# Experts of a routed layer: rows gathered and turned in quarters per block of 32, by VectorE and ScalarE, instead of in quads of 128 by TensorE

## The chip, the core and the metric

One core of one Trainium2 chip runs the whole kernel, one launch, everything in float32. The time is device microseconds of one execution. Changes are judged by the median of several runs.

## What is computed

The reference is one layer of a backbone with a mixer in front and a mixture of experts behind. Only the experts matter here. 1024 tokens of width 1024 are routed, each to two of 32 experts, and each expert is a SwiGLU network of width 512:

```python
def routed_experts(t, expert, gate, w_gate, w_up, w_down):
    ...
    buf = jnp.zeros((n_blocks * EXPERT_BLOCK, d), t.dtype).at[dest].set(t[tok_s])
    ...
    def block_ffn(args):
        xb, e = args
        return (jax.nn.silu(xb @ w_gate[e]) * (xb @ w_up[e])) @ w_down[e]
    ...
    y = yb.reshape(n_blocks * EXPERT_BLOCK, d)[dest] * g_s[:, None]
    return jnp.zeros((n_tok, d), y.dtype).at[tok_s].add(y)
```

The input t of the experts is the normalized stream, scaled by (1 + scale) and shifted by a vector over the width.

## The kernel before

The assignments of tokens to experts are sorted by expert into blocks of 32 rows (SUB), and each block belongs to one expert. Four blocks (SUBS) are a quad, 128 rows. In the profiled run there are 78 blocks of 22 experts. Weights of an expert are three matrices of 2 MB. They are loaded by the queue of SyncE (SPq) into three raw slots for gate and up (raw_hidden) and two for down (raw_down), and copied from there, gate and up by VectorE into now_hidden in eight pieces (copy_hidden), down by ScalarE into now_down in four (copy_down). A raw slot is free for a new load once it is copied.

The function routing works out which token stands in which row. TensorE sums one-hot matrices (row_hot, part_hot) into a table of token numbers, VectorE turns it into integers (tok), and GpSimd gathers the first rows by them from the normalized stream (xn2, named xn in the profile) into the tiles i_x. When the plan is ready (semaphore routed), the engines go on to the function experts.

There each engine runs the same list of blocks (the helper blocks, unrolled, q for the quad, s for the block in it, b = 4q + s), in an order that is written out by hand and held together by semaphores:

- GpSimd gathers a quad, 128 rows of 4 KB, two quads ahead (gather).
- TensorE turns a quad of x in eight 128x128 transposes (turn_x, line 2739) into two banks of PSUM, once in four blocks. For each block it then does hidden(b + 1) (line 2747, 32 matmuls over eight pieces of the width and four groups of columns) and down(b) (line 2759, 16 matmuls).
- ScalarE scales and shifts the turned quad on its way from PSUM to i_xm (shape, line 2793, 8 activations of 128x128 per quad, spread as 3, 3 and 2 over three blocks), applies Silu (gate, line 2803), copies down weights where the expert changes (line 2810), and issues the four stores of a finished quad (line 2825).
- VectorE copies gate and up weights where the expert changes (line 2849), multiplies the two halves of hidden and turns the product in 32x32 blocks (mix, lines 2865 and 2869), and scales the result (keep_y, line 2861).

TensorE's down(b) waits for mix(b), one hidden earlier in its own order, so that there is a whole hidden between the end of a block's hidden and the need for its mix. The last function, combine, gathers the results by token and normalizes them.

Of the kernel before, what the change touches and what calls it, by code (L numbers as in the profile page):

```python
# [20 lines left out]
P = 128  # L21
D = 1024
# [20 lines left out]
COUNT = 96  # L43
SMALL = COUNT + P
# [2316 lines left out]

def routing(m, block):
# [9 lines left out]
    tok = m.keep["tok"] = m.sb("tok", [P, QUADS + 2], I32)  # L2372
# [5 lines left out]
    xg = m.keep["xg"] = [m.sb(f"i_x{u}", [P, D]) for u in range(2)]  # L2378
    gathered = m.keep["gathered"] = [m.sem(f"i_gathered{u}", lasting=True) for u in range(2)]
# [24 lines left out]
    part_hot, row_hot = m.sb("r_part_hot", [P, PICKS, QUADS], F32R), m.sb("r_row_hot", [P, PICKS, P], F32R)  # L2404
    is_part = m.sb("r_is_part", [P, PICKS, QUADS])
# [20 lines left out]
    @block.gpsimd  # L2426
    def _(pool):
        pool.wait_ge(token_ready, 1)
        for u in range(2):
            pool.indirect_dma_start(out=xg[u][:, :], out_offset=None, in_=d["xn2"],  # L2430
                                    in_offset=bass.IndirectOffsetOnAxis(ap=tok[:, u:u + 1], axis=0)).then_inc(gathered[u], 16)

    @block.vector
    def _(dve):
# [72 lines left out]
        def each_pick(ap, n):  # L2507
            return ap.unsqueeze(2).to_broadcast([P, PICKS, n])

        nearest(part_of[:, :], flat_row, 1.0 / P, 0.5 / P - 0.5)  # L2510
        link(stt(in_part[:, :], part_of[:, :], -float(P), flat_row, ALU.mult, ALU.add))
        link(tt(is_part[:, :, :], each_pick(part_of[:, :], QUADS),
                small[:, COUNT:COUNT + QUADS].unsqueeze(1).to_broadcast([P, PICKS, QUADS]), ALU.is_equal))
        for j in range(2):
            here = slice(j * TL, (j + 1) * TL)
            tt(part_hot[:, here, :], is_part[:, here, :], ids[:, :].unsqueeze(2).to_broadcast([P, TL, QUADS]), ALU.mult)
            tt(row_hot[:, here, :], in_part[:, here].unsqueeze(2).to_broadcast([P, TL, P]),
               small[:, COUNT:COUNT + P].unsqueeze(1).to_broadcast([P, TL, P]), ALU.is_equal).then_inc(picked, 1)

        nc.vector.memset(tok[:, QUADS:], 0)  # L2520
# [16 lines left out]
        cp(tok[:, 0:QUADS], m.bank(2, QUADS)).then_inc(token_ready, 1)  # L2537
# [21 lines left out]
    def _(pe):  # L2559
# [34 lines left out]
def experts(m, block):  # L2594
# [19 lines left out]
    xm = [m.sb(f"i_xm{u}", [P, KD, P]) for u in U2]  # L2614
    rep_g, run_mod, mod_ready = m.keep["rep_g"], m.keep["run_mod"], m.sem("i_mod_ready")
    routed, gate_loaded, first_kept = m.keep["routed"], m.keep["gate_loaded"], m.sem("i_first_kept")
# [5 lines left out]
    x_turned = [m.sem(f"i_x_turned{u}") for u in U2]  # L2622
    x_kept = [m.sem(f"i_x_kept{u}") for u in U2]
# [4 lines left out]
    X_PARTS = ((0, 3), (3, 6), (6, 8), (8, 8))  # L2628
# [44 lines left out]
    def run_columns(x, k):  # L2673

        return x[:, :].rearrange("t (a p r) -> t a r p", p=P, r=RUN)[:, k // RUN, k % RUN, :]
# [46 lines left out]
    @block.gpsimd  # L2722
    def _(pool):
        def gather(q, i, u):
            pool.wait_ge(x_turned[u], i)
            pool.indirect_dma_start(out=xg[u][:, :], out_offset=None, in_=d["xn2"],  # L2726
                                    in_offset=bass.IndirectOffsetOnAxis(ap=tok[:, q:q + 1], axis=0)).then_inc(gathered[u], 16)

        pool.wait_ge(routed, 1)
        nc.gpsimd.memset(nothing[:, :], 0.0).then_inc(nothing_ready, 1)  # L2730
        blocks(pool, start=lambda q, i, u: gather(q + 2, i + 1, u))
# [372 lines left out]
```

## Time and profile before

| | |
|---|---|
| median of 3 runs | 1712.03 us (1709.75 to 1712.45) |
| span of the profiled execution | 1710.9 us |
| TensorE busy, whole span | 1513.6 us, 88% |
| VectorE, ScalarE, GpSimd busy | 928.0, 691.7, 209.5 us |
| experts, first to last matmul of hidden | 1188.8 to 1645.9 us |
| routing's last part ahead of it | from 1169 us |
| mean granted clock of TensorE | 0.948 |

The profiled execution has no time of its own beside its span; the span is 1.1 us below the median of the runs, so that a sum made against it holds for the median too. Times in rows are microseconds from the start of the span. In a timeline row the first number is the start, the second the time from the start of the first instruction to the end of the last one of the row. What stands in brackets is the idle time of the engine before it and what ended it. A float32 matmul counts as two instructions, so that a block's hidden is x64 and its down x32.

### The profile page before, as it was taken

Reading aid. Unit: us, or ns where it says so; the run is one execution under the profiler, and the core shown is the slowest. Engines: PE = TensorE matmul, PEld = TensorE weight load, DVE = VectorE, ACT = ScalarE, POOL = GpSimd, SP = SyncE. Lnnn points to the kernel's source line nnn. Section 1 sums busy time; section 2 is a strip of 40 time slices with the busy share of each in tenths; the row PEclk is TensorE's granted clock in tenths of the full one; section 3 lists DMA queues with packets and bytes.
Section 4 is the critical chain, followed back from the end, with each engine's and each line's share of the span. In section 5 each row is a group of like instructions: output and inputs, shape, how many; then the busy total and the mean of one; then the engine's idle time right before and its main releaser. Section 6 shows DMA issues by size and latency. Waiting matters only on the chain. (4 is left out here: it accounts for less than half of the span.)

```text
span 1710.9 us, 47254 instructions
## 1 busy us (share of the span) xinstructions
PE 1513.6 (88%) x19436; PEld 1110.0 (65%) x19436; DVE 928.0 (54%) x1855; ACT 691.7 (40%) x1585; POOL 209.5 (12%) x274
## 2 busy tenths in 40 slices
PE   4799998999968899977999979873999999999868
PEld 2588886779857788864666667762555555555433
DVE  5798752331125556649999846666151543545416
ACT  5544431012334455435777724432142423443321
POOL 0000101000034535404000000000000000000014
PEclk9899999999977999999999989885999999999989
DMA  9312315551133344231011033316849589999976
GB/s 363 115 62 90 114 62 205 175 165 39 59 114 109 115 127 127 84 104 50 26 54 34 13 121 148 136 76 265 354 136 409 222 324 413 400 401 418 409 251 251
DMA packets 115267, 305.34 MB, mean 178 GB/s; under 512 B 11010, under 2 KB 57682, under 8 KB 106074
## 3 DMA queue, kind: packets, MB, share of 16 engines
q1 hardware_dynamic: 93178, 244.95, 37.8%
q0 software_dynamic: 10336, 46.67, 7.8%
q10 hardware_dynamic: 11520, 10.49, 2.0%
q8 instruction: 161, 2.64, 0.6%
q14 instruction: 72, 0.59, 0.1%
HBM read 256.41 MB, written 45.67 MB: 177 GB/s over the span
## 5 line engine op out<-in xcount | busy, mean ns | idle before, releaser
L2747 PE MATMUL psum<-now_hidden,i_xm 128*32 128x256 f32 x4992 | 291.0, 385 | 9.8 <-DVE now_hidden L2849 6.4
L2747 PEld LDWEIGHTS psum<-now_hidden,i_xm 128*32 128x32 f32 x4992 | 160.0, 111 | 132.0 <-issue 27.6
L2759 PE MATMUL psum<-now_down,i_hT 128*32 128x256 f32 x2464 | 147.7, 379 | 5.8 <-ACT now_down L2810 5.8
L2865 DVE TENSOR_TENSOR i_h<-i_silu,psum 128x128 f32<-128x128 f32 x78 | 22.2, 285 | 219.6 <-ACT i_silu L2803 219.6
L2793 ACT ACTIVATE i_xm<-psum,run_mod 128x128 f32<-128x128 f32 x163 | 63.3, 457 | 152.1 <-issue 125.7
L2759 PEld LDWEIGHTS psum<-now_down,i_hT 128*32 128x32 f32 x2464 | 81.4, 110 | 58.9 <-ACT now_down L2810 9.2
L2849 DVE COPY now_hidden<-raw_hidden 128x1024 f32 x168 | 104.4, 693 | 21.2 <-DMA raw_hidden<-in_w_up 11.9
L124 PE MATMUL psum<-hT_head,wm_head 128*128 128x512 f32 (+1 forms) x256 | 96.6, 377 | 11.8 <-DVE hT_rest L415 7.5
L1918 PE MATMUL psum<-dkT,f_qT 64*128 64x512 f32 (+1 forms) x384 | 90.7, 580 | 18.4 <-ACT f_E L1968 15.9
L1968 ACT ACTIVATE f_E<-psum,f_mx 128x1280 f32<-128x1280 f32 (+2 forms) x96 | 92.8, 971 | 19.9 <-DVE f_mx L2029 19.1
L124 PE MATMUL psum<-hT_head,wm_rest 128*128 128x512 f32 (+1 forms) x256 | 94.6, 369 | 0.0
L124 PE MATMUL psum<-hT_rest,wm_head 128*128 128x512 f32 (+1 forms) x256 | 94.6, 369 | 0.0
L1940 PE MATMUL psum<-dv,f_AT 128*128 128x128 f32 x640 | 84.7, 281 | 4.7 <-DVE f_o L2049 4.7
L2810 ACT ACTIVATE now_down<-raw_down 128x1024 f32 x84 | 82.0, 1054 | 12.7 <-DMA raw_down<-in_w_down 8.0
L2803 ACT ACTIVATE i_silu<-psum 128x128 f32<-128x128 f32 x78 | 21.7, 278 | 152.7 <-PE psum L2747 151.7
L1940 PEld LDWEIGHTS psum<-dv,f_AT 128*128 128x128 f32 x640 | 78.6, 196 | 6.4 <-DVE f_o L2049 6.4
L124 PE MATMUL psum<-wt_rest,hT_head 128*128 128x512 f32 x208 | 82.1, 395 | 0.0
L1499 ACT ACTIVATE e_pc<-psum 128x128 f32<-128x128 f32 x100 | 26.4, 284 | 127.5 <-PE psum L1359 126.5
L1974 ACT ACTIVATE f_AT<-psum 128x512 f32<-128x512 f32 (+1 forms) x96 | 50.5, 526 | 66.8 <-PE psum L1930 66.8
L662 DVE SCALAR_TENSOR_TENSOR conv<-padded,cw,conv 128x1282 f32<-128x1282 f32 x48 | 74.6, 1554 | 1.7
L2284 PE MATMUL psum<-w_out_head,g_yT 128*128 128x512 f32 x128 | 57.3, 448 | 15.6 <-ACT g_yT L1799 11.6
L2726 POOL DMA_INDIRECT i_x<-xn,tok x20 | 18.9, 945 | 418.3 <-PE psum L2739 418.3
(378 smaller groups left out, 3049.7 us busy)
## 6 DMA issues: line engine op xcount, KB each, us to landing
raw_hidden<-in_w_gate SPq DMA_DIRECT2D x22, 2048.0 KB, 25.0
raw_hidden<-in_w_up SPq DMA_DIRECT2D x22, 2048.0 KB, 29.5
raw_down<-in_w_down SPq DMA_DIRECT2D x22, 2048.0 KB, 19.9
wa_late<-in_w_ada POOLq DMA_DIRECT2D x16, 1024.0 KB, 6.9
yb<-i_y ACTq DMA_DIRECT2D x80, 128.0 KB, 11.5
wa<-in_w_ada SPq DMA_DIRECT2D x8, 1024.0 KB, 13.7
wt<-in_w_in SPq DMA_DIRECT2D x4, 2048.0 KB, 8.8
wm<-in_w_in SPq DMA_DIRECT2D x12, 512.0 KB, 3.8
```

The lines of the kernel that those rows point to most:

```text
L124: last = nc.tensor.matmul(out, a, b, start=(first and n == 0), stop=(final and n == 2))
L662: ins = nc.vector.scalar_tensor_tensor(y, padded[u][:, j:j + wide], cw[:, c * CONV + j:c * CONV + j + 1], y, ALU.mult, ALU.add)
L1918: last = nc.tensor.matmul(scores(c, key, key + w), qT[t % 2][rows, h, :], dkT[rows, h, key:key + w], start=True, stop=True)
L1940: last = nc.tensor.matmul(m.bank(7, P, h * P), AT[n % 2][:, t, :], dv[:, t, h * P:(h + 1) * P], start=(t == 0), stop=(t == TT - 1))
L1968: nc.scalar.activation(E[n % 2][c][:, a:z], scores(c, a, z), ACT.Exp, bias=mx[n % 2][c][:, 2:3], scale=SC, accum_out=rs[n % 2][c][:, part: ...
L1974: nc.scalar.activation(AT[n % 2][:, t0:t0 + w, :].rearrange("p t n -> p (t n)"), m.bank(6, w * P), ACT.Copy).then_inc(kept[g], 1)
L2284: nc.tensor.matmul(m.bank(2 + c), yT[t % 2][:, k, :], w[:, k, here], start=(k == 0 and n == 0), stop=False)
L2747: last = nc.tensor.matmul(by_blocks(hidden_bank(s)[j * SUB:(j + 1) * SUB, :]), xm[u][:, k, s * SUB:(s + 1) * SUB], columns_of(now["hidden" ...
L2759: last = nc.tensor.matmul(down_bank(s)[j * SUB:(j + 1) * SUB, :], hT[s % 2][:, k * SUB:(k + 1) * SUB], now["down"][:, k, j * WIDE:(j + 1) ...
L2793: last = nc.scalar.activation(xm[u][:, k, :], m.bank(k // 4)[:, k % 4 * P:(k % 4 + 1) * P], ACT.Identity, scale=run_mod[:, 1, k:k + 1], bi ...
L2810: nc.scalar.activation(now["down"][:, k, :], down_slot(place, k), ACT.Copy).then_inc(copied["down"], 1)
L2849: nc.vector.tensor_copy(now["hidden"][:, :, k, :], loaded[:, :, k, :]).then_inc(copied["hidden"], 1)
```

## The change

Each block of 32 rows is gathered by itself. The gather reads quarters of rows: partition 32a + t of the tile holds quarter a of the row of token t, so that a tile is 128 partitions of 256 elements, 1 KB each. VectorE turns it in 32x32 blocks, which puts the width on the partitions and the 32 tokens on the columns, in the tile i_xt. ScalarE scales and shifts that into i_xm, in eight activations of 128x32 for each block. Four tiles of each kind are in a ring, and the turn and the scaling run three blocks ahead (AHEAD). TensorE's turn_x and ScalarE's shape are gone, and with them their two banks. In routing the table of tokens has 96 columns, one for each block, and is made four times, once for each group of 32 partitions; its operands are float32 now, not the rounded fp32r.

```diff
-    for n in range(PICKS): ...
-            last = nc.tensor.matmul(m.bank(2, QUADS), row_hot[:, n, :], part_hot[:, n, :], start=(n == 0), stop=(n == PICKS - 1))
+            for a in range(SUBS):
+                last = nc.tensor.matmul(m.bank(2, BLOCKS)[a * SUB:(a + 1) * SUB, :], row_hot[:, n, :], part_hot[:, n, :], start=(n == 0), stop=(n == PICKS - 1),
+                                        tile_position=(0, a * SUB))
...
-        cp(tok[:, 0:QUADS], m.bank(2, QUADS)).then_inc(token_ready, 1)
+        ts(tok[:, 0:BLOCKS], m.bank(2, BLOCKS), float(SUBS), small[:, QUARTER:QUARTER + 1], ALU.mult, ALU.add).then_inc(token_ready, 1)
...
 GpSimd
-            pool.wait_ge(x_turned[u], i)
-            pool.indirect_dma_start(out=xg[u][:, :], out_offset=None, in_=d["xn2"], ...
+            pool.wait_ge(x_turned, b - RING + 1)
+            pool.indirect_dma_start(out=xg[b % RING][:, :], out_offset=None, in_=quarters(d["xn2"]), ...
...
 TensorE
-        def turn_x(i, u):
-            pe.wait_ge(gathered[u], 16 * i + 16)
-            pe.wait_ge(x_kept[1 - u], i + u)
-            for k in range(KD):
-                last = nc.tensor.transpose(m.bank(k // 4)[:, k % 4 * P:(k % 4 + 1) * P], run_columns(xg[u], k), ident)
-            last.then_inc(x_turned[u], 1)
...
-            if r == 0:
-                pe.wait_ge(x_kept[v], i + u + 1)
+            pe.wait_ge(x_kept, b + 2)
             pe.wait_ge(mixed, b)
...
 ScalarE
-            if X_PARTS[s][0] < X_PARTS[s][1]:
-                shape(i + u, 1 - u, X_PARTS[s])
             gate(b + 1, (s + 1) % SUBS)
             with act.If(here < after):
                 copy_down(here + 1, b)
+            modulate(b + AHEAD)
...
+        def modulate(b):
+            act.wait_ge(x_turned, b + 1)
+            if b >= RING:
+                act.wait_ge(used["hidden"], (b - RING + 1) * KD)
+            for k in range(KD):
+                last = nc.scalar.activation(xm[b % RING][:, k, :], xt[b % 2][:, k, :], ACT.Identity,
                                             scale=run_mod[:, 1, k:k + 1], bias=run_mod[:, 0, k:k + 1])
+            last.then_inc(x_kept, 1)
...
 VectorE
+        def turn_x(b):
+            dve.wait_ge(gathered[b % RING], 16 * (b // RING) + 16)
+            if b >= 2:
+                dve.wait_ge(x_kept, b - 1)
+            nc.vector.transpose(xt[b % 2][:, :, :], run_columns(xg[b % RING])).then_inc(x_turned, 1)
...
             mix(b + 1, (s + 1) % SUBS)
             keep_y(b, i, u, s)
+            turn_x(b + AHEAD)
```

ScalarE's program at the end of a quad, before. The rows of ISA and REGISTER are waits, loads of registers and the like; the names i_xm and i_y are the tiles of scaled x and of results.

```order
L2825 DMA yb<-i_y_15270 32x4x256 x4
L2654 TENSOR_LOAD ranks
L2654 ISA x2
L2654 TENSOR_LOAD ranks
L2654 ISA x2
L2793 ACTIVATE i_xm_15278<-psum,run_mod 128x128 x3
L2803 ACTIVATE i_silu<-psum 128x128
L2818 COMPARE_AND_BRANCH
```

And now, at such a place, from the end of a copy of down weights (line 2812) on.

```order
L2812 ACTIVATE now_down<-raw_down 128x1024
L2818 UNCONDITIONAL_BRANCH
L2798 ACTIVATE i_xm_15334<-i_xt_15330,run_mod 128x32 x8
L2826 DMA yb<-i_y_15322 32x4x256 x4
L2663 TENSOR_LOAD ranks
L2663 ISA x2
L2663 TENSOR_LOAD ranks
L2663 ISA x2
L2805 ACTIVATE i_silu<-psum 128x128
L2818 COMPARE_AND_BRANCH
```

The eight activations stand between a block's Silu and copies and the next block's Silu, ahead of the stores, and in every block.

VectorE's program now, from the end of one copy of gate and up weights on to the next block (i_x is the gathered tile).

```order
L2853 COPY now_hidden<-raw_hidden 128x2x512
L2887 UNCONDITIONAL_BRANCH
L2663 TENSOR_LOAD ranks
L2663 ISA x2
L2680 ISA x3
L2869 TENSOR_TENSOR i_h_15326<-i_silu,psum 128x128
L2873 STREAM_TRANSPOSE i_hT_15328<-i_h_15326 128x128
L2865 TENSOR_TENSOR i_y_15323<-psum,rep_g 128x256
L2880 STREAM_TRANSPOSE i_xt_15331<-i_x_14944 128x256
L2887 COMPARE_AND_BRANCH
```

The transpose of line 2880 is new, behind the mix and the result of each block, and nothing else of this list has moved.

## Rows read from the trace of the kernel before

**Rows 1.** Windows: busy time (count) of PE, PEld, DVE, ACT, POOL, clock, DMA share, GB/s
```profile
1160.00:1180.00 20.00, 5.45 (x22) 4.22 (x22) 17.04 (x78) 0.21 (x1) 1.80 (x2) 0.50 0.49 193
...
1240.00:1260.00 20.00, 19.89 (x352) 11.91 (x355) 5.45 (x14) 3.85 (x11) 0.94 (x1) 1.00 0.22 56
...
1400.00:1420.00 20.00, 19.96 (x352) 11.65 (x348) 14.48 (x30) 11.68 (x20) 0.95 (x1) 1.00 0.66 222
1420.00:1440.00 20.00, 18.03 (x320) 10.54 (x311) 3.07 (x9) 7.07 (x15) 0.94 (x1) 1.00 1.01 417
...
1460.00:1465.00 5.00, 4.90 (x92) 3.13 (x96) 2.27 (x7) 3.95 (x7) 0.00 (x0) 1.00 0.76 261
...
1600.00:1620.00 20.00, 19.71 (x348) 11.90 (x344) 7.76 (x17) 8.85 (x16) 0.94 (x1) 1.00 1.01 412
```

**Rows 2.** Timeline, the end of one quad and the start of the next
```profile
1309.43 1.16 PE L2739 MATMUL psum<-mask,i_x 128*128 128x128 f32 x8
...
1310.02 2.59 ACTq L2825 DMA_DIRECT2D yb<-i_y  x4
...
1310.52 3.66 PE L2747 MATMUL psum<-now_hidden,i_xm 128*32 128x256 f32 x64
...
1313.85 1.16 ACT L2793 ACTIVATE i_xm<-psum,run_mod 128x128 f32<-128x128 f32 x3 [5.74 <-issue]
...
1315.84 3.66 PE L2747 MATMUL psum<-now_hidden,i_xm 128*32 128x256 f32 x64
```

**Rows 3.** Timeline, routing's end and the first block
```profile
1173.81 3.59 PE L2575 MATMUL psum<-r_part_hot,r_row_hot 128*128 128x24 f32 x16 [6.71 <-DVE r_row_hot L2517]
...
1177.44 0.18 DVE L2537 CAST tok<-psum 128x24 int32<-128x24 f32 x1
...
1186.18 1.94 PE L2739 MATMUL psum<-mask,i_x 128*128 128x128 f32 x8 [8.27 <-issue]
1188.23 2.90 ACT L2793 ACTIVATE i_xm<-psum,run_mod 128x128 f32<-128x128 f32 x8 [26.37 <-PE psum L2739]
...
1188.82 5.92 PE L2747 MATMUL psum<-now_hidden,i_xm 128*32 128x256 f32 x64 [0.70 <-ACT i_xm L2793]
```

**Rows 4.** Timeline, short activations from SBUF, elsewhere in the kernel
```profile
465.55 0.25 ACT L957 ACTIVATE G<-ggc 128x80 f32<-128x80 f32 x1
465.71 0.25 ACT L958 ACTIVATE G<-ge 128x80 f32<-128x80 f32 x1
...
575.49 2.49 ACT L1132 ACTIVATE e_dec<-e_rows,G 128x128 f32<-128x128 f32 x8
```

**Rows 5.** Groups by line and form: busy, mean ns, idle before
```profile
L2869 DVE STREAM_TRANSPOSE i_hT<-i_h 128x128 f32<-128x128 f32 x78 | 24.3, 312 | 2.8 <-DVE i_h L2865 0.2
```

**Rows 6.** Timeline, three changes of expert in a row
```profile
1257.08 3.66 PE L2747 MATMUL psum<-now_hidden,i_xm 128*32 128x256 f32 x64
...
1264.37 5.19 DVE L2849 COPY now_hidden<-raw_hidden 128x1024 f32 x8 [0.64 <-PE psum L2747]
...
1269.12 3.91 ACT L2810 ACTIVATE now_down<-raw_down 128x1024 f32 x4
...
1270.59 4.91 DVE L2849 COPY now_hidden<-raw_hidden 128x1024 f32 x8 [0.18 <-issue]
...
1281.05 3.90 ACT L2810 ACTIVATE now_down<-raw_down 128x1024 f32 x4 [2.06 <-DMA raw_down<-in_w_down]
...
1287.95 2.37 PE L2747 MATMUL psum<-now_hidden,i_xm 128*32 128x256 f32 x40
```

**Rows 7.** Timeline, waits for weights near the end
```profile
1590.74 6.35 PE L2747 MATMUL psum<-now_hidden,i_xm 128*32 128x256 f32 x64 [3.64 <-DVE now_hidden L2849]
...
1620.98 4.91 DVE L2849 COPY now_hidden<-raw_hidden 128x1024 f32 x8 [5.14 <-DMA raw_hidden<-in_w_up]
```

**Rows 8.** DMA queues, 1160 to 1660 us: packets, MB, share of 16 engines
```profile
q10 hardware_dynamic: 11520, 10.49, 6.7%
q0 software_dynamic: 3168, 11.54, 6.5%
```

More of the change, by code:

```diff
@@ L43 @@
 COUNT = 96
+QUARTER = 70
+AHEAD = 3
+RING = SUBS
 SMALL = COUNT + P
@@ L2371, in routing @@
     ranks = m.keep["ranks"] = m.sb("ranks", [P, RANKS], I32)
-    tok = m.keep["tok"] = m.sb("tok", [P, QUADS + 2], I32)
+    tok = m.keep["tok"] = m.sb("tok", [P, BLOCKS + AHEAD + RING], I32)
     raw = m.keep["raw"]
@@ L2428, in _ @@
         pool.wait_ge(token_ready, 1)
-        for u in range(2):
-            pool.indirect_dma_start(out=xg[u][:, :], out_offset=None, in_=d["xn2"],
+        for u in range(RING):
+            pool.indirect_dma_start(out=xg[u][:, :], out_offset=None, in_=quarters(d["xn2"]),
                                     in_offset=bass.IndirectOffsetOnAxis(ap=tok[:, u:u + 1], axis=0)).then_inc(gathered[u], 16)
@@ L2723, in _, with gather, body, hidden @@
     def _(pool):
-        def gather(q, i, u):
-            pool.wait_ge(x_turned[u], i)
-            pool.indirect_dma_start(out=xg[u][:, :], out_offset=None, in_=d["xn2"],
-                                    in_offset=bass.IndirectOffsetOnAxis(ap=tok[:, q:q + 1], axis=0)).then_inc(gathered[u], 16)
+        def gather(b):
+            pool.wait_ge(x_turned, b - RING + 1)
+            pool.indirect_dma_start(out=xg[b % RING][:, :], out_offset=None, in_=quarters(d["xn2"]),
+                                    in_offset=bass.IndirectOffsetOnAxis(ap=tok[:, b:b + 1], axis=0)).then_inc(gathered[b % RING], 16)
+        def body(q, i, u, s):
+            gather(q * SUBS + s + AHEAD + RING)
         pool.wait_ge(routed, 1)
+        for b in range(AHEAD):
+            gather(b + RING)
         nc.gpsimd.memset(nothing[:, :], 0.0).then_inc(nothing_ready, 1)
-        blocks(pool, start=lambda q, i, u: gather(q + 2, i + 1, u))
+        nb = blocks(pool, block=body)
+        for u in range(RING):
+            pool.wait_ge(gathered[u], ((nb + AHEAD + 2 * RING - 1 - u) >> 2) * 16)
     @block.tensor
     def _(pe):
-        def turn_x(i, u):
-            pe.wait_ge(gathered[u], 16 * i + 16)
-            pe.wait_ge(x_kept[1 - u], i + u)
-            for k in range(KD):
-                last = nc.tensor.transpose(m.bank(k // 4)[:, k % 4 * P:(k % 4 + 1) * P], run_columns(xg[u], k), ident)
-            last.then_inc(x_turned[u], 1)
-        def hidden(b, u, s, place, ks):
+        def hidden(b, s, place, ks):
             pe.wait_ge(copied["hidden"], place * KD + ks[-1] + 1)
@@ L2829, in _ @@
         act.wait_ge(mod_ready, 1)
-        shape(0, 0, (0, KD))
+        modulate(0)
         act.wait_ge(loads["down"][0], 16)
@@ L2833, in _ @@
             nc.scalar.activation(now["down"][:, k, :], raw["down"][:, 0, k, :], ACT.Copy).then_inc(copied["down"], 1)
+        modulate(1)
         gate(0, 0)
+        for b in range(2, AHEAD):
+            modulate(b)
         nq = (blocks(act, block=body, end=store) + (SUBS - 1)) >> 2
@@ L2893, in _ @@
         ahead = [after, look(2)]
+        turn_x(1)
         mix(0, 0)
+        for b in range(2, AHEAD):
+            turn_x(b)
         blocks(dve, block=body)
@@ L3054, in constants @@
     small[:, 69] = NORM_EPS
+    small[:, QUARTER] = i // SUB
     ids = (np.arange(P)[:, None] + P * np.arange(TL)[None, :]).astype(np.float32)
```

67 lines of the change are left out of this document (28 added, 39 removed).

## The prediction

> **What bounds the kernel now.** I read the 20 us windows first. Once the experts run, TensorE is busy for 19.9 of 20 us at a granted clock of 1.00 while the DMA engines are nearly idle (1240 to 1260) [rows 1]. This is a stretch that TensorE bounds. From 1420 on it is different: DMA share is 1.0 from the window at 1420 to the one at 1600 (the first and the last of ten stand there), at some 415 GB/s [rows 1]. In this second stretch both are full, and the transfers of weights set the pace: the last expert's gate and up weights land at 1621.0, and VectorE has waited 5.1 us for them [rows 7]. The window 1400 to 1420, with DMA at 0.66, is where the second stretch begins; in the timeline the first load of it is issued at about 1410. So what the change saves on TensorE before 1410 moves everything. What it saves between 1410 and 1621 is lost in longer waits for weights, except for gaps in the DMA stream. After 1621 it counts again.
>
> The timeline of one quad shows what TensorE pays for the turn: transposes start at 1309.43, the next hidden at 1310.52, so 1.09 us. A block without a turn takes 1315.84 - 1310.52 = 5.32 us, a quad 4 x 5.32 + 1.09 = 22.4 [rows 2]. TensorE's timeline has 21 such rows. The first is the one at 1186.18 [rows 3]. Of the 20 others ten start up to 1400, nine from 1425 to 1615, and one at 1641.
>
> **What is removed.** Ten turns before 1410, 10 x 1.09 = -10.9 us. Nine in the DMA stretch, 0. One behind it, -1.1.
>
> **What is added to ScalarE.** 8 activations of 128x32 from SBUF for each block, with a pointer for scale and one for bias. None of this size is in the trace. Those of 128x128 out of PSUM with both pointers follow each other in (2.90 - 0.46) / 7 = 0.35 us [rows 3]; e_dec, 128x128 from SBUF with one pointer, in (2.49 - 0.45) / 7 = 0.29 (the 0.46 and 0.45 are what a single one takes); two of 128x80 from SBUF without pointers in 0.16 [rows 4]. Bounds for one of ours are 0.13 and 0.35, thus 1.2 to 2.9 us for eight. I take 0.23, nearest to e_dec less its 96 columns more: 7 x 0.23 + 0.35 = 2.0 us per block, 8 us per quad, where the shape took some 3 (1.16 for three of its eight [rows 2]). ScalarE has the room: it is busy 3.9 of 20 us in a long run of one expert [rows 1].
> The Trainium skill (VectorE: DVE Perf Modes, "The TRN2 errata") says that instructions of ScalarE and VectorE with a source in SBUF pay a fixed extra latency each, and that many small tiles pay it each time. By its 224 cycles and 32 more at 1.2 GHz an estimate from that page is 0.21 us each, 1.7 us for eight. This speaks against cutting the quad's eight activations into 32.
>
> **What is added to VectorE.** One transpose of 128x256 per block. That of 128x128 takes 0.31 us [rows 5]; the new one lies between 0.31 and twice that, 0.62, and I take 0.45, nearer to the lower end as the fixed part of an instruction is paid once, with 0.05 to start it. Its input has a stride of eight elements, which may be why it would be at the upper end.
>
> **Does it stay hidden?** The new work closes a loop between two engines. ScalarE's Silu of block b+1 releases VectorE's mix (0.31 later, 0.63 long), then comes the result of block b (0.39), then the turn (0.50), then ScalarE's eight activations (0.06 + 2.0), and behind them in ScalarE's order the next Silu, with some 0.3 for the loads of registers. That is 4.2 us. Once in a quad the stores come between: 2.59 us to issue, and 1.24 until the next activation [rows 2], of which 0.3 is counted, so 3.5; I take 3.0, since loads of registers partly lie under the work. A quad of the loop is 4 x 4.2 + 3.0 = 19.8, TensorE's is 21.3. The Silu comes up to 3 us late behind the stores, and there is a hidden of 3.3 us and more between it and the need for its mix. So it is hidden in the long runs of one expert, with 1.5 us per quad to spare. Without that cover each microsecond of the loop costs one.
>
> It is not hidden where experts change block by block, which happens three times in a row around 1258, 1334 and 1396. There VectorE is the bound: from copy to copy 1270.59 - 1264.37 = 6.22 us against TensorE's 5.32 [rows 6]. The turn makes that 6.7, and with a gather of GpSimd for every block more of the copies will be the longer 5.2 instead of 4.9 [rows 6]. ScalarE's copy of down weights (3.9) is now followed by 2.0 instead of 1.2 us, and waits for the turn. Today such a run of three, from hidden at 1257.08 to hidden at 1287.95, takes 30.9 us for five blocks, that is 26.6 of work, 2.2 of two turns and 2.1 of waits [rows 6]. I make the waits after the change 1.7 behind VectorE, 0.9 behind ScalarE's copies and 1.0 for stores that fall in: 3.6. That is +1.5 for each of three runs, +4.5 (bounds 0 and +8).
>
> **Routing.** The picks go from 16 records of fp32r to 64 matmuls in float32, 128 records of 96 columns. TensorE's clock there is 0.50, its lower level, 1.2 GHz [rows 1]. At such a clock a record of 256 columns takes 5.92 / 64 = 0.093 us [rows 3], at full clock 3.66 / 64 = 0.057 [rows 2]. By columns alone a record of 96 is 0.035 at the lower clock; I take 0.045, since short records overlap less well, 5.8 us against 3.6, +2.2. Bounds are 0.035, +0.9, and 0.093, +8.3. The cast to tok comes right behind the picks today [rows 3], so that this goes fully to the first gather. That brings a quarter of the bytes: 8.7 us from tok at 1177.44 to the first transpose [rows 3] should shrink by 1. From landing to the first hidden it is 2.64 now (1186.18 to 1188.82), then 0.5 + 2.0 + 0.1, the same. Sum for the start +1.2 (0 to +7).
>
> **DMA.** The bytes of the gathers stay the same, the rows shrink from 4 KB to 1 KB. The gathers (q0) moved 11.54 MB at 6.5% of 500 us, 355 GB/s, the stores with rows of 1 KB (q10) 10.49 MB at 6.7%, 313 GB/s [rows 8]. In the second stretch some 40 blocks of 128 KB, 5.2 MB, cost 16.8 instead of 14.8 us: +2.0 (0 to +4). Against it, gaps of the DMA stream, where slots came free late, shrink, since TensorE arrives earlier at each change. The largest is in the 5 us from 1460, at 0.76, thus 1.2 us [rows 1], and two more have some 0.7 each: -1.5 of 2.5.
>
> **Sum.** -10.9 + 4.5 + 1.2 = -5.2 at the start of the second stretch, +0.5 in it, -1.1 + 1.1 behind it, the second because the last expert's wait will be longer. A wait of 3.64 us ahead of 1590.74 left hidden at 6.35 instead of 3.66 us [rows 2, 7]; this would cost 2.7 and may not come, and I take 1.1. In all -4.7, a span of 1706.2, and about 1707.3 for the median.
>
> **Rivals.**
> 1. The saving is given back wholly: the runs of three cost +8, or the picks are at their upper bound. -4.7 + 3.5 gives 1711, no difference. For it: three separate costs, each with a wide bound. Against: each must go near its end.
> 2. Slower: the loop of ScalarE and VectorE becomes the bound. It decides when eight activations take more than 2.4 us (the loop's quad is then 21.3) and loses against before from 2.7 on (22.4). At 2.9, the cost of the 128x128 form [rows 3], the quad is 23.4, +1.0 over before in each of ten quads, and with +4.5, +1.2 and +0.5 the time is 1728. For it: 0.35 is a measured row of the same two-pointer form. Against: e_dec at 0.29 with four times the columns.
> 3. The transfers do not bind in the second stretch as I read it, and TensorE's nine turns there count in part: the DMA stream has queued loads ahead, and TensorE is busy for 19.7 of 20 us even in the last of the ten windows [rows 1]. Half of 9.8 more gives 1702.
> The Trainium skill (DMA: Bandwidth & Descriptors, the table of its opening) puts the line rate at transfers of 512 B and more; by that the 1 KB rows would cost nothing and the sum would be 2.0 lower, 1705.3.
>
> **Chances.** Forecast (1703 to 1709.5) 0.45; rival 1 0.22; rival 2 0.18, with a spread from 1715 to 1735; rival 3 0.15. About 0.2% (3.4 us) is what a measurement can tell from no change, so faster means below 1708.6: most of the forecast and all of rival 3, 0.51. Same: rival 1 and the rest of the forecast, 0.28. Slower 0.21. The range leaves out the upper part of rival 2 and the lowest part of rival 3: 1698 to 1721.
>
> **What would show it.** No transposes on TensorE, and its quads in the long runs 21.3 us apart. The eight activations at about 2.0 us, the transpose at 0.45. VectorE's copies in a run of three 6.7 apart. Picks of 5.8 us, the first hidden at 1190. The first load of the second stretch issued at about 1405 instead of 1410, and the last copy of gate and up weights at about 1616.5 instead of 1621. I am wrong if ScalarE's eight take over 2.4, or if the last landing does not move with the start of the second stretch.

## The result and the profile after

The changed kernel takes 1715.05 us (median of 20 runs) against 1708.73 for the kernel before on the same chip. The ratio is 1.0034, 95% interval 1.0023 to 1.0044. By this ratio it is 5.8 us slower, where 4.7 us faster was forecast. One run of each kernel stood far above its others (2505.84 us before, 2224.01 after); the ratio is that of the fast runs. The profiled execution of the changed kernel has a span of 1715.9 us.

ScalarE and VectorE first, by groups of lines and forms, 1160 to 1660 us (busy, mean ns, idle before), and the DMA queue of the gathers in that stretch:

```profile
L2798 ACT ACTIVATE i_xm<-i_xt,run_mod 128x32 f32<-128x32 f32 x640 | 203.5, 401 | 163.7 <-DVE i_xt L2880 160.3 <-PE psum L2756 3.4
L2880 DVE STREAM_TRANSPOSE i_xt<-i_x 128x256 f32<-128x256 f32 x80 | 51.0, 637 | 5.3 <-DMA i_x<-xn,tok 5.3
...
q0 software_dynamic: 4032, 11.02, 6.0%
```

Windows that answer to [rows 1] (busy and count of PE, PEld, DVE, ACT, POOL, then clock, DMA share, GB/s):

```profile
1240.00:1260.00 20.00, 19.64 (x356) 11.38 (x352) 9.58 (x20) 10.12 (x33) 3.15 (x4) 1.00 0.19 53
...
1400.00:1420.00 20.00, 16.23 (x284) 8.65 (x276) 12.29 (x25) 17.27 (x33) 3.25 (x3) 1.00 0.68 258
...
1600.00:1620.00 20.00, 17.43 (x312) 9.95 (x304) 9.32 (x21) 13.69 (x38) 3.04 (x3) 1.00 1.01 409
```

In the long run (1240) TensorE is nearly as busy as before, 19.6 of 20 us instead of 19.9. At changes of expert (1400) ScalarE is busy for 17.3 of 20 us and TensorE for 16.2, where it was 20.0. From 1420 on the DMA share is 1.0 again.

The timeline has the eight activations of a block as one row of 2.54 us, so they follow each other in (2.54 - 0.40) / 7 = 0.31 us. VectorE's turn takes 0.64 us.

TensorE in a long run of one expert, the counterpart of [rows 2]:

```profile
1290.31 3.66 PE L2756 MATMUL psum<-now_hidden,i_xm 128*32 128x256 f32 x64
1293.78 1.92 PE L2768 MATMUL psum<-now_down,i_hT 128*32 128x256 f32 x32
1295.78 3.66 PE L2756 MATMUL psum<-now_hidden,i_xm 128*32 128x256 f32 x64
```

From hidden to hidden it is 5.47 us, where it was 5.32. The gap lies behind down, 2.00 instead of 1.84. Next come a part of a run of three changes, and whom TensorE waited for from 1180 to 1655 us (us in total, times, longest):

```profile
1269.55 1.93 PE L2768 MATMUL psum<-now_down,i_hT 128*32 128x256 f32 x32 [0.58 <-ACT now_down L2812]
1272.08 3.66 PE L2756 MATMUL psum<-now_hidden,i_xm 128*32 128x256 f32 x64 [0.59 <-ACT i_xm L2798]
1275.94 1.93 PE L2768 MATMUL psum<-now_down,i_hT 128*32 128x256 f32 x32 [0.20 <-ACT now_down L2812]
1278.45 3.66 PE L2756 MATMUL psum<-now_hidden,i_xm 128*32 128x256 f32 x64 [0.58 <-ACT i_xm L2798]
```

```profile
PE psum L2756 <- ACT i_xm L2798: 22.6, 20, 10.3
PE psum L2756 <- DVE now_hidden L2853: 10.6, 6, 5.3
PE psum L2768 <- ACT now_down L2812: 6.2, 11, 2.2
```

TensorE now waits for scaled blocks 20 times. Two of these waits, 10.3 and 2.3 us, are at the start, one of 0.79 stands behind stores, and the other 17, of 0.2 to 0.6 us, come at changes of expert, of which there are 21. Down of block b can start when ScalarE has copied its weights. The scaling of block b+2, which the hidden behind this down wants, stands behind the same copies in ScalarE's order. It takes 2.54 us, and the down only 1.92.

The routing's picks, the last landing and the hidden behind it, which answer to [rows 3, 7], and the end of the stage:

```profile
1169.94 5.10 PE L2584 MATMUL psum<-r_part_hot,r_row_hot 128*32 128x96 f32 x128 [6.64 <-DVE r_part_hot L2525]
...
1619.90 2.50 DVE L2853 COPY now_hidden<-raw_hidden 128x1024 f32 x4 [5.89 <-DMA raw_hidden<-in_w_up]
...
1622.46 4.99 PE L2756 MATMUL psum<-now_hidden,i_xm 128*32 128x256 f32 x64 [3.79 <-DVE now_hidden L2853]
...
1648.07 0.28 ACT L2805 ACTIVATE i_silu<-psum 128x128 f32<-128x128 f32 x1 [3.73 <-issue]
1648.93 0.39 DVE L2865 TENSOR_TENSOR i_y<-psum,rep_g 128x256 f32<-128x256 f32 x1
1649.89 0.72 ACT L2798 ACTIVATE i_xm<-i_xt,run_mod 128x32 f32<-128x32 f32 x2 [1.55 <-DVE i_xt L2880]
1650.13 0.95 POOL L2735 DMA_INDIRECT i_x<-xn,tok  x1 [7.15 <-DVE i_xt L2880]
...
1653.39 0.95 ACTq L2826 DMA_DIRECT2D yb<-i_y  x2
1662.76 0.23 DVE L2989 TENSOR_SCALAR j_by_alpha<-mask 128x128 f32<-128x128 f32 x1 [12.90 <-PEq L3042]
```

The outcome of the last block is there at 1648.93, and the combination starts 13.8 us later, at 1662.76. Meanwhile ScalarE scales and GpSimd gathers blocks that don't exist. In the kernel before it took 9.8 us (1648.06 to 1657.82).

The phases ahead of the experts vary by some us from execution to execution. So all times below count from one instruction of the routing that all kernels have (r_M from r_E on VectorE, at 1158.44 before and 1154.62 after). A block's time is the start of its hidden product, block 77 is the last. "Turnover" is from the last outcome on VectorE to the combination. "Plain" is the median from hidden to hidden over blocks 3 to 61, without blocks that hold a turn, and "excess" what these take in all over that median.

```
kernel                 b12    b38    b63   last landing  b77   combination turnover plain excess  ratio [95%]
before                 98.6  248.4  393.5  462.5  484.2   499.4    9.8   5.39   3.2
after                  99.6  247.0  392.7  465.3  487.3   508.1   13.8   5.48  14.4  1.0034 [1.0023, 1.0044]
e1 four ahead          99.9  248.6  392.2  467.1  489.9   510.0   13.0   5.47  13.5  1.0018 [1.0002, 1.0035]
e2 one activation      96.8  243.0  385.5  461.5  483.5   503.4   13.1   5.46  10.5  1.0013 [0.9991, 1.0035]
e3 GpSimd stores       98.1  246.0  388.5  462.6  484.3   503.7   14.0   5.52   8.4  0.9998 [0.9983, 1.0013]
e4 flat turn           98.6  245.8  392.1  464.5  486.2   506.5   12.7   5.47  15.1  1.0029 [1.0013, 1.0045]
e5 nothing past end    97.8  245.5  391.2  462.6  484.6   502.3   11.0   5.47  14.3  1.0014 [0.9998, 1.0030]
e6 e1, wait out        97.9  246.4  389.4  463.4  485.2   504.4   13.4   5.38  17.0  1.0015 [0.9993, 1.0037]
e7 before, Pool waits  97.9  247.2  392.9  462.8  484.0   499.7    9.9   5.40   2.8  1.0013 [0.9997, 1.0029]
e8 before, more waits  98.0  248.7  395.0  464.5  485.7   501.1   10.0   5.47   2.4  1.0020 [1.0001, 1.0039]
e9 e5 with scalings    98.8  246.1  391.2  463.2  484.8   502.2    9.7   5.46  14.4  0.9996 [0.9979, 1.0013]
e10 combined           98.6  242.8  382.0  458.6  480.0   496.3   10.8   5.38   8.9  0.9966 [0.9953, 0.9979]
e11 before, less bytes 97.4  247.3  392.7         473.9   490.4   11.0   5.40   1.4  0.9923 [0.9896, 0.9949]
e12 after, less bytes  98.1  247.8  393.2         476.0   495.4   13.9   5.48  15.6  0.9961 [0.9942, 0.9980]
e13 before, GpSimd st. 98.2  247.5  391.2  462.2  485.2   503.5   12.9   5.42   0.5  1.0010 [0.9999, 1.0021]
e14 e3 and e5          98.1  245.1  387.1  461.0  483.3   501.7   12.9   5.48   9.6  0.9996 [0.9977, 1.0015]
e15 e10, less bytes    98.6  243.0  382.1         462.9   479.5   11.2   5.36  10.9  0.9880 [0.9859, 0.9901]
e16 e10, ScalarE st.   97.9  242.8  385.7  459.1  480.5   496.3   10.4   5.37  14.0  0.9971 [0.9959, 0.9983]
```

The ratios are to the kernel before. In the kernels with fewer bytes the last landing isn't given. Landmarks are of one execution each, and show more or less than the ratios, which are of several: the combination comes 8.7 us later here, and the times are 5.8 apart. Those of before, e7 and e8 show how far such a row spreads where little or nothing was changed (462.5 to 464.5 at the last landing). Up to block 63 the changed kernel, e5 and e9 do the same work, and e12 does it with fewer bytes; they reach it at 391.2 to 393.2.

### The profile page after: what moved, and what is told of

Same layout as the page of the kernel before. It is cut to its first block and busy times, and to the rows that moved or that the text cites. A ratio compares the mean times of both kernels' runs of the same rounds, so it can differ in the third digit from the quotient of the medians.

```text
span 1715.9 us, 47968 instructions
## 1 busy us (share of the span) xinstructions
PE 1496.3 (87%) x19380; PEld 1094.1 (64%) x19380; DVE 969.4 (56%) x1935; ACT 828.7 (48%) x2062; POOL 273.3 (16%) x336
## 5 line engine op out<-in xcount | busy, mean ns | idle before, releaser
L2798 ACT ACTIVATE i_xm<-i_xt,run_mod 128x32 f32<-128x32 f32 x640 | 203.5, 401 | 163.7 <-DVE i_xt L2880 160.3
L2735 POOL DMA_INDIRECT i_x<-xn,tok x80 | 80.5, 1007 | 389.8 <-DVE i_xt L2880 389.8
L127 PE MATMUL psum<-hT_head,wm_head 128*128 128x512 f32 (+1 forms) x256 | 97.0, 379 | 11.2 <-DVE hT_rest L418 6.9
L1921 PE MATMUL psum<-dkT,f_qT 64*128 64x512 f32 (+1 forms) x384 | 91.2, 583 | 17.3 <-ACT f_E L1971 14.9
L2287 PE MATMUL psum<-w_out_head,g_yT 128*128 128x512 f32 x128 | 56.5, 441 | 14.5 <-ACT g_yT L1802 10.5
L2031 DVE TENSOR_REDUCE f_mx<-psum 128x1 f32<-128x768 f32 x64 | 60.9, 951 | 13.5 <-PE psum L1921 13.5
```

Of the source, the lines that this page charges most:

```text
L127: last = nc.tensor.matmul(out, a, b, start=(first and n == 0), stop=(final and n == 2))
L1921: last = nc.tensor.matmul(scores(c, key, key + w), qT[t % 2][rows, h, :], dkT[rows, h, key:key + w], start=True, stop=True)
L2031: link(nc.vector.tensor_reduce(x[:, 1:2], scores(c, NC, TOK), AX, ALU.max))
L2735: pool.indirect_dma_start(out=xg[b % RING][:, :], out_offset=None, in_=quarters(d["xn2"]), in_offset=bass.IndirectOffsetOnAxis(ap=tok[:, b ...
L2798: last = nc.scalar.activation(xm[b % RING][:, k, :], xt[b % 2][:, k, :], ACT.Identity, scale=run_mod[:, 1, k:k + 1], bias=run_mod[:, 0, k: ...
```

## The experiments

**e1, e6: looking one block further.** e1 sets `AHEAD = 4`. e6 adds

```diff
-            pe.wait_ge(x_kept, b + 2)
+            if b < 2:
+                pe.wait_ge(x_kept, b + 2)
```

> The changed kernel with the turn and the scaling one block further ahead (four instead of three); all is computed. Theory A (the look-ahead is too short at a change of expert: TensorE's next hidden product wants the scaled block that stands behind the weight copies in ScalarE's order, and eight activations take 2.54 us against 1.92 us of down product, so about 0.58 us is waited at nearly every change): those waits vanish from TensorE's list, ahead of 1410 us that is about 5 us, and the time falls 3 to 5 us below the changed kernel, to about the kernel before. The end of the stage gets no shorter, or about 2 us longer, since one more block past the end is turned and scaled ahead of the last stores. Rival B (ScalarE's total per block is what binds): ScalarE's work is the same, so the waits only move to another semaphore and the time stays within 1 us of the changed kernel.

> The changed kernel with the turn and the scaling four blocks ahead, and TensorE's wait for the scaled block taken out of all but the first two blocks (with four ahead the wait for the product of the last block already implies it); all is computed. If that extra wait costs the 0.09 to 0.11 us by which a block without a change of expert is longer (5.46 against 5.37 us), the 27 blocks from the first copy of the first group to the next group of loads take 3 us less than with four ahead and the wait (153.6 us there), and the time falls 2 to 4 us below that kernel's. If the blocks are longer by something else, both stay as they are.

In e1 TensorE's waits for the scaled block fell from 20 to 4 and by 10.3 us, as theory A had it, but the other three in this list grew by 7.1 us in all (issue, which stands for a wait that the profile puts down to nothing, from 2.4 us):

```profile
PE psum L2756 <- DVE now_hidden L2853: 12.7, 6, 5.4
PE psum L2756 <- ACT i_xm L2798: 12.3, 4, 10.2
PE psum L2768 <- ACT now_down L2812: 8.2, 10, 2.2
PE psum L2756 <- issue: 5.4, 15, 1.0
```

Block 63 starts at 392.2, in the changed kernel at 392.7. The ratio fell by 0.16%, 2.7 us, which is within its interval. Alone, this is nearer to the rival. In e6 the plain block is back at 5.3:

```profile
1289.44 3.66 PE L2756 MATMUL psum<-now_hidden,i_xm 128*32 128x256 f32 x64
1292.91 1.91 PE L2768 MATMUL psum<-now_down,i_hT 128*32 128x256 f32 x32
1294.77 3.66 PE L2756 MATMUL psum<-now_hidden,i_xm 128*32 128x256 f32 x64
```

From hidden to hidden it is 5.33 us, and from down to hidden 1.86. Block 63 is 2.8 us ahead of e1's, but from block 12 to 38, where about 3 us less was expected, e6 takes 148.5 us and e1 148.7. The time doesn't show a gain (1.0015 against 1.0018). One event in this execution of e6 hides it:

```profile
1350.42 3.54 PE L2768 MATMUL psum<-now_down,i_hT 128*32 128x256 f32 x32 [2.17 <-ACT now_down L2813]
```

TensorE waited 2.17 us for ScalarE's copy of down weights, which had itself waited 1.45 us for their landing. Behind this wait the granted clock was 0.54 from 1350.4 to 1354.0 us, and the down took 3.54 us instead of 1.92. e16, which does the same as e6 up to block 38 and had no such wait there, takes 144.9 us for the stretch, 3.8 less than e1.

**e8: the same wait added to the kernel before**, a line `pe.wait_ge(routed, 1)` behind `pe.wait_ge(mixed, b)`, met since the routing.

> The kernel before with one more wait of TensorE in every block, on a semaphore that has long been reached; all is computed. If a wait more costs about 0.1 us a block (the changed kernel has one more in three blocks of four), the 27 blocks from the first copy of the first group to the next group of loads grow from 152.4 to about 155 us, and the time rises by 3 to 8 us. If it costs nothing where it is already met, both stay within 1 us.

The first matmul of a hidden already waits for two semaphores in the kernel before, that of the mix and that of the copied weights. In the block ahead of a turn it waits for scaled x as a third. Blocks with two grew by the added wait, those with three did not:

```profile
1318.50 3.66 PE L2747 MATMUL psum<-now_hidden,i_xm 128*32 128x256 f32 x64
1321.97 1.92 PE L2759 MATMUL psum<-now_down,i_hT 128*32 128x256 f32 x32
1323.82 1.17 PE L2739 MATMUL psum<-mask,i_x 128*128 128x128 f32 x8
1324.91 3.66 PE L2747 MATMUL psum<-now_hidden,i_xm 128*32 128x256 f32 x64
1328.39 1.91 PE L2759 MATMUL psum<-now_down,i_hT 128*32 128x256 f32 x32
1330.44 3.66 PE L2747 MATMUL psum<-now_hidden,i_xm 128*32 128x256 f32 x64
```

The block with a turn takes 6.41 us, of which 1.09 is the turn: as before, though the added wait stands there too. The next one takes 5.53, plain blocks there 5.42 to 5.49 instead of 5.31 to 5.38. The block ahead of a turn takes 5.42 to 5.47 in either kernel. With e6 this shows, from both sides, a cost of 0.11 us for a third semaphore ahead of a block's hidden, though it is long met; a fourth shows no cost. The kernel before had the third in one block of four, the changed one has it in all. From block 12 to 38 e8 takes 150.7 us, e7 149.3 and the kernel before 149.8, so 0.9 to 1.4 us more, where 2.6 was expected. The time rose by 0.20%, but that of e7, where only GpSimd waits longer at the end, by 0.13% against the same runs of the kernel before. So the blocks show the cost, and the time does not.

**e2: ScalarE's time taken away.** The eight activations become one `nc.scalar.activation(xm[b % RING][:, :, :], xt[b % 2][:, :, :], ACT.Copy)`.

> The changed kernel with the eight scaling activations of a block made one copy of 128x256 on ScalarE; the scale and the shift are left out. Theory A and B alike (ScalarE's 2.54 us for a block is the cause, by place or by sum): a block costs about 0.5 us instead, the waits of TensorE for the scaled block go from 22.6 to under 12 us (the first stays), the end of the stage gets 2 to 3 us shorter, and the time falls 6 to 10 us, to 1705 or below. Rival C (the cost is TensorE's own, some 0.09 us more in every one of the blocks for one more wait, and the picks): the time falls less than 3 us, and blocks inside a run of one expert stay at about 5.46 us.

```profile
L2797 ACT ACTIVATE i_xm<-i_xt 128x256 f32<-128x256 f32 x80 | 33.1, 414 | 180.6 <-DVE i_xt L2877 180.6
```

This kernel leaves scale and shift out. 2.1 us less a block on ScalarE brought 7.2 us at block 63, but 3.8 at the last landing and 0.21% in the time, 3.6 us where 6 to 10 was expected and inside its interval. Of the 7.2 us, 2.8 are there at block 12, from the start of the stage, and the excess fell by 3.9. Plain blocks did not change (5.46). So ScalarE's sum doesn't bind in the long runs. Its place at the start and at the changes costs, and half of what is won is gone when the last weights land.

**e3: the stores on GpSimd.** `store` moves, as it is, from ScalarE's block to GpSimd's, with the wait for `y_kept` ahead of it.

> The changed kernel with the stores of the outcome issued by GpSimd instead of ScalarE; all is computed. If the four store issues are part of what makes ScalarE late at each fourth block (a wait of 0.79 us for the scaled block behind stores at 1226.84 us) and of the last block's delay (stores from 1650.33 to 1654.34 us), the time falls 2 to 4 us below the changed kernel. If the lateness comes from the activations alone, it stays within 1 us; and if GpSimd, which now waits for the last kept block ahead of its gathers, brings the gathers late, VectorE's wait for them grows and the time rises by several us.

This brought more than expected: the time is 0.36%, 6.2 us, under the changed kernel, and the intervals of the two don't touch. The excess is 8.4 instead of 14.4. Four store issues, and the wait for the last outcome ahead of them, stood between ScalarE's scaling and its next Silu.

**e4: the turn's stride.** `"t (p r) -> t r p"` becomes `"t (r p) -> t r p"`.

> The changed kernel with VectorE's turn reading the gathered tile in the order in which it lies instead of with a step of eight elements; the columns then land in other places, so the outcome differs, the work is the same in number. If the step is what makes the turn 0.64 us where 0.45 was predicted, the turn falls to about 0.45 us. Since VectorE isn't what TensorE waits for, the time stays within 1 us of the changed kernel either way; if the turn were the late one (theory D), the waits of 0.58 us at changes of expert would fall by 0.19 each, 3 us in all.

```profile
L2880 DVE STREAM_TRANSPOSE i_xt<-i_x 128x256 f32<-128x256 f32 x80 | 34.3, 429 | 5.7 <-DMA i_x<-xn,tok 5.7
```

The turn takes 0.43 instead of 0.64 us: the stride was the difference. The time didn't move (1.0029 against 1.0034).

**e5, e9, e7: the end of the stage.** e5 puts a branch `if nb > b - 1` around `gather(b)`, `turn_x(b)` and `modulate(b)` in the last quads. e9 takes it off `modulate`, and VectorE counts the missing turns as done. e7 is the kernel before with `pool.wait_ge(y_kept, nb)` at the end of GpSimd's blocks.

> The changed kernel with nothing gathered, turned or scaled for blocks more than one past the last (a branch on the number of blocks in the last quads, on GpSimd, VectorE and ScalarE); all is computed. From the last hidden product to the first row of the combination the changed kernel took 20.9 us, the kernel before 15.2. Theory A (the work for blocks that do not exist stands ahead of the last stores and of GpSimd's arrival at the end of the stage): this stretch falls by 3 to 6 us and the time with it. Rival B (what is longer there is the turnover between stages, code and semaphores, whatever the engines did): it falls by at most the 2.5 us by which the last stores go out earlier. Rival C: no change.

> The kernel that does nothing past the end (11.0 us from the last outcome on VectorE to the combination, where the changed kernel took 13.8 and the kernel before 9.8), but with ScalarE's scalings of the blocks past the end put back, as in the changed kernel; gathers and turns past the end stay left out. If GpSimd's last gather made the stretch long (theory A), it stays about 11 us. If ScalarE's eight activations ahead of and among the last stores did (theory B), it goes back to 13 to 14 us, and the time rises by 2 to 3 us.

> The kernel before, in which GpSimd at the end of the stage also waits until the last block's outcome is kept, so that it comes to the end of the stage as late as in the changed kernel; all is computed. If GpSimd's late arrival is what lengthens the stretch from the last store issue to the combination (8.4 us in the changed kernel, 5.9 before), it becomes about 8.4 us here, and the time rises by 2 to 3 us over the kernel before. If the longer stretch comes from ScalarE, VectorE or the code of the changed kernel, it stays 5.9 us and the time is that of the kernel before within 1 us.

The end of e9, then of e7:

```profile
1645.76 0.41 DVE L2876 TENSOR_TENSOR i_y<-psum,rep_g 128x256 f32<-128x256 f32 x1
1646.11 0.72 ACT L2809 ACTIVATE i_xm<-i_xt,run_mod 128x32 f32<-128x32 f32 x2 [0.94 <-DVEq L2906]
...
1648.89 0.46 ACTq L2837 DMA_DIRECT2D yb<-i_y  x1
1655.43 0.23 DVE L3003 TENSOR_SCALAR j_by_alpha<-mask 128x128 f32<-128x128 f32 x1 [9.26 <-PEq L3056]
```

```profile
1639.51 0.39 DVE L2862 TENSOR_TENSOR i_y<-psum,rep_g 128x256 f32<-128x256 f32 x1
1640.36 4.78 ACTq L2826 DMA_DIRECT2D yb<-i_y  x4
1649.45 0.23 DVE L2974 TENSOR_SCALAR j_by_alpha<-mask 128x128 f32<-128x128 f32 x1 [9.56 <-PEq L3027]
```

The turnover is 12.7 to 14.0 us in the six profiles with gathers past the end and all bytes, 11.0 and 9.7 without them. Scaling past the end (e9) doesn't lengthen it, nor does GpSimd that only waits (e7). So it is the late gather or the turn with it, as theory A of e9 has it, some 3 us of turnover. In the time e5 is 0.20% and e9 0.38% under the changed kernel. How the late gather does it is not settled: e13 and e14, where GpSimd issues stores last, have 12.9, but the combined kernels e10 and e15, where it does so too, 10.8 and 11.2.

**e10, e13, e14, e16: what adds up.** e10 has four ahead, the wait out (e6), nothing past the end (e5) and GpSimd's stores (e3). e14 has only the last two, e16 all but GpSimd's stores, e13 is the kernel before with GpSimd's stores.

> The changed kernel with all that helped put together: turn and scaling four blocks ahead, no wait of TensorE for the scaled block after the first two, the stores issued by GpSimd, nothing done past the end; all is computed. Theory A (each of the losses is its own: 3 us at the end, 2 to 3 at the stores, 1 to 2 in the waits): 5 to 7 us below the changed kernel, so 0 to 2 us under the kernel before, and no more, since the last 200 us go by the transfers. Theory B (what is gained before the transfers bind is all given back): 2 to 3 us below the changed kernel, from the end of the stage alone.

> The kernel before with its stores issued by GpSimd instead of ScalarE; all is computed. It asks whose gain the combined kernel's 0.34% is. Theory A (ScalarE's four store issues were late only for the changed kernel, which has eight activations a block beside them): the kernel before gains nothing from it, within 2 us. Rival B (the gain of the combined kernel is that of the stores, whatever the gathers): it is 4 to 6 us faster than the kernel before.

> The changed kernel with the stores issued by GpSimd and nothing done past the end, but three blocks ahead and with TensorE's wait for the scaled block in every block; all is computed. If the parts add up, it lies between: the blocks without a change of expert stay at 5.43 to 5.48 us, and it is 2 to 4 us slower than the combined kernel (whose blocks take 5.32 to 5.38), about as fast as the kernel before or 1 to 3 us faster.

> The combined kernel with the stores back on ScalarE; all is computed. GpSimd then issues nothing in the last quad, as in the kernel before. Theory A (a late issue of a DMA by GpSimd, gather or store, is what lengthens the turnover between the stages): from the last store issue to the combination 5 to 6.5 us instead of the combined kernel's 7.5, while ScalarE's four store issues cost some 0.5 to 1 us at each fourth block and at changes of expert: at the 63rd block 4 to 8 us behind the combined kernel, and 1 to 3 us slower in all. Rival B (the stores' place does nothing once four blocks are ahead): at the 63rd block within 1 us of the combined kernel, and as fast or faster.

e10 is 0.34% faster than the kernel before, e16 0.29%; both beat both kernels. Against the changed kernel e10 is 0.68%, 11.6 us, ahead, more than the 5 to 7 that theory A added up. e13 gained nothing, so this is not the gain of the stores' place alone. e14 stands 0.30% behind e10, 5 us where 2 to 4 was expected. In e16 block 63 is 3.7 us behind e10's, but the last landing 0.5: the waits for transfers evened it out. From its last store issue to the combination it is 6.9 us, where theory A wanted 5 to 6.5, and its turnover (10.4) is hardly under e10's, so theory A is not borne out. e16 differs from e6 only in the last quads, yet is 0.44% faster, more than the 3 us of turnover explain. Of the profiled executions, e6's is 3.6 us behind already at block 38, where both do the same; 3.1 of that come with the wait shown under e6 and the slow down behind it. Whether such events make up the rest of the difference in the times is not shown. Where e10's lead went is seen in its timeline at block 64 (VectorE's copy, TensorE's hidden):

```profile
1541.55 4.91 DVE L2865 COPY now_hidden<-raw_hidden 128x1024 f32 x8 [5.61 <-DMA raw_hidden<-in_w_up]
1544.10 6.24 PE L2773 MATMUL psum<-now_hidden,i_xm 128*32 128x256 f32 x64 [4.62 <-DVE now_hidden L2865]
```

VectorE waits 5.61 us for the transfer and TensorE 4.62 us for VectorE. Behind that wait the granted clock was 0.55 from 1544 to 1550 us, and the hidden took 6.24 us instead of 3.66.

**e11, e12, e15: a third of the weight bytes left out**, in the kernel before, the changed one and e10:

```diff
-        load_runs("up", raw["hidden"][:, h, 1, :, :], loaded["hidden"][h])
+        if u > 2:
+            sp.sem_inc(loaded["hidden"][h], 16)
+        else:
+            load_runs("up", raw["hidden"][:, h, 1, :, :], loaded["hidden"][h])
```

> The kernel before with a third of the weight bytes left out: from the fourth expert on the up weights aren't loaded (those that lie in the buffer are used, so the outcome differs; the work of the engines is the same). It is the yardstick of the next kernel, and shows how much of the time the transfers set: the windows from 1420 us on were at a DMA share of 0.98 to 1.03, so TensorE should no longer wait, and the time falls by 20 to 35 us.

> The changed kernel with the same third of the weight bytes left out. Theory A (the change does free TensorE, 1.09 us a turn less 4 times 0.11 us of waits in 20 groups, some 13 us, but the kernel waits for transfers instead): against the kernel before with the same bytes left out it is 3 to 7 us faster, 13 gained less 6 at the end of the stage and some at changes of expert. Rival B (the gain is lost in the engines: ScalarE's 2.54 us a block, the waits): it is as much slower as with all bytes, 3 to 6 us.

> The combined kernel with the same third of the weight bytes left out as in the two runs of that kind (the outcome differs in the same way). The combined kernel was 11.5 us ahead of the kernel before at the 63rd block and only 3.9 at the last weights' landing, where waits for transfers of 4.5 us and more stood. Theory A (the transfers took the rest): with a third of them left out it keeps 10 to 13 us at the last block and is 8 to 12 us faster than the kernel before with the same bytes left out. Rival B (the rest went elsewhere): 3 to 6 us faster, as with all bytes.

The transfers cost the kernel before less than I thought, 0.77% or 13 us. In e12 no window of 20 us from 1420 to 1620 has a DMA share over 0.95, and the changed kernel is still 0.38% behind e11. So theory A fell: as it stands, the change gives TensorE no lead for the transfers to take. e15 against e11 is the other half: it is 11.0 us ahead at the last block, where e10 was 4.2 ahead of the kernel before. In e10 waits for transfers, and the lower clock behind them, take most of the lead between blocks 63 and 77; in e15, whose granted clock stays at its upper level there, nothing is lost. The times say less: e15 is 0.43% ahead of e11, under the 8 to 12 us expected, and e10 0.34% ahead of the kernel before.

## Why the prediction was wrong

The steps that failed are the place of ScalarE's work at the changes of expert (+4.5), the wait added to TensorE (not in the sum), and the end of the stage (0). The landmarks of the two profiled executions put a number on each stretch. The first load of the second stretch was forecast 5.2 us earlier and came 0.9 later, 6.1 off. The second stretch was forecast at +0.5 and took 1.8 more, 1.3 off. From the last landing to the combination 0 was forecast and 6.0 came. That makes 13.4 us between -4.7 and +8.7.

- **The turns, -10.9.** Each is gone and was worth 1.09 us; e8 shows it again. But a quad of four plain blocks got only 0.70 us shorter (from block 21 to 25, 22.53 to 21.83 us), mainly since three of four blocks took on a third semaphore, 0.11 each. This term was not in the sum: 0.33 in each of the ten quads ahead of 1410, 3.3 us. The kernel before shows it to whoever looks for it, 5.43 us for the block ahead of each turn against 5.32 for the others. The prediction's quad of 22.4 took all four at 5.32.
- **The eight activations, 2.0 us.** They take 2.54. The Trainium skill (VectorE: DVE Perf Modes, "The TRN2 errata") gave an estimate of 0.21 each; the measured 0.31 decides. Its warning of many small tiles bore out: 0.31 each for 32 columns, where e_dec had 0.29 for 128, and 2.54 for eight of 128x32 where e2's one of 128x256, without pointers, takes 0.41.
- **The turn, 0.45 us**, took 0.64, by its stride. It cost nothing in the time (e4).
- **"Hidden in the long runs"** was right, though the eight passed the 2.4 us at which rival 2 was to decide: quads took 21.8 us, and e2 left plain blocks as they were. With the measured 2.54 and 0.64 my loop makes some 22.5 us a quad, so it was counted too long.
- **The runs of three, +4.5.** Copies in them are 6.3 to 6.5 us apart, once 6.7, where 6.7 was forecast. The wait appeared elsewhere, behind ScalarE's copies, and at single changes too: the excess over plain blocks rose from 6.6 us (3.2 and 3.4 in blocks with a turn) to 14.4 over blocks 3 to 61, +7.8. e3, e10 and e2 lower it. This is the wait that the prediction had wrong: it asked whether the Silu comes late, not when the block that the next hidden wants is scaled.
- **The start, +1.2.** This came about as forecast. Picks took 5.10 us instead of 3.59, +1.5 where +2.2 was forecast, the first hidden came 0.6 later and block 12 1.0 later.
- **The second stretch, +0.5.** The rows of 1 KB, priced at +2.0, cost nothing in DMA time: 11.02 MB in 6.0% of the stretch, before 11.54 in 6.5% [rows 8]. By the Trainium skill (DMA: Bandwidth & Descriptors, the table of its opening) they should cost nothing; the trace agrees. The last landing came 2.7 us later, 465.3 for 462.5, which is within 1 us of e8's and so hardly beyond the spread. The first load of the second stretch, forecast 5.2 earlier, came 0.9 later (252.8 for 251.9).
- **Behind it, 0.** This term failed most clearly: from the last landing to the combination it is 42.9 us instead of 36.8, +6.0. The two prices in it came: the turn is gone, and the hidden behind the last long wait took 4.99 us instead of 3.66, at a granted clock of 0.73 from 1622 to 1628. What it left out is the end of the stage, 4.1 in the turnover and 1.6 from the last hidden to its outcome. Some 3 of the turnover are gone with the gathers and turns past the end (e5). The 1.6 come from ScalarE's last Silu, 6.2 us after the start of the last hidden, before 4.0. It stands behind the stores of the quad ahead: with the stores on GpSimd it is 3.7 (e3, e10, e14), with one activation for eight still 6.0 (e2). With ScalarE's stores it varies from 4.2 to 6.9 between kernels.

Of the rivals, 1 had the right kind of cause, several costs that add up, but it gave back 3.5 us beyond the forecast and ended at no difference; 10.5 more than the forecast were given back. Rival 2 had the outcome, slower from 1715 on, and its condition was met (2.54 over 2.4), but its mechanism was not at work: the quads in the long runs stayed at 21.8 us, and e2 didn't shorten them. That its lower end meets the measured time is luck. Rival 3 had no object, as the changed kernel had no lead to let through; where there is one (e10), the second stretch takes most of it.

## What to carry to other kernels

Work removed from the busiest engine is worth its time less what each step now costs there: count the semaphores that each step waits for, met ones too, and look in the trace before for steps that already have one more. A look-ahead must be checked where a long copy stands ahead of the prepared tile in the helper's order. What a loop does past its last block can be paid at the end of the stage: here the late gathers or turns were, the late scalings were not. A lead can also be lost behind a wait, when the granted clock falls with it.

## What the hardware showed

- TensorE waiting for a third semaphore ahead of a block's hidden: 0.11 us, though long met (e6, e8). A fourth: no cost seen (e8).
- Behind a wait of 2.17 us TensorE's granted clock was 0.54 for 3.6 us, and a down took 3.54 us instead of 1.92 (e6).
- Activations of 128x32 from SBUF with two pointers: 0.40 us alone, 0.31 apart in a row. One of 128x256 without pointers takes 0.41.
- A transpose of 128x256 on VectorE: 0.43 us read as it lies, 0.64 with a step of eight elements.
- The turnover between two stages is 12.7 to 14.0 us where GpSimd gathers in the last block, 9.7 to 11.0 where GpSimd issues nothing late (before, e5, e7, e8, e9, e11, e16). Late stores by GpSimd without late gathers gave 12.9 in e13 and e14, 10.8 in e10 and 11.2 in e15.
